# A two-layer hybrid backbone: modulation blocks at other places of VectorE's queue, three output-projection blocks with their pooled halves between the steps of the head norm, and the first expert pieces split after the mixer

## The diff under test

- Layer 0, first scan: levels 4 to 6 carry no modulation block; two stand ahead of the state updates, three after them. Second scan: levels 5 and 6 carry none; two stand ahead of the state updates, and the output blocks carry five instead of seven.
- The first three output blocks add up their pooled four of eight input tiles (`pool_part`) before, in the middle of and after the head norm's matmuls, and take the heads' four tiles last. Each of the eight blocks has a bank without a near predecessor; the norm's sums and its broadcast lie in other banks. Squares and sums go by token chunk instead of by head.
- Two of the four splits of VectorE that stood ahead of the head norm's reciprocal move in front of and between the output additions.
- Layer 1: the first four expert halves are split after the block loop, two ahead of the root of the next norm and two behind its modulation.

```diff
@@ -60,8 +60,8 @@
 ADA_SEQ += [(0, b) for b in range(2 * KT, ADA_BLKS)] + [(1, b) for b in range(ADA_BLKS)]
 ADA_N = len(ADA_SEQ)
 ADA_GATE1, ADA_MOD2 = ADA_FIRST + KT, ADA_FIRST + 3 * KT
-ADA_SCAN1 = ADA_FIRST + 3 + LEVELS
-ADA_WO = ADA_SCAN1 + LEVELS
+ADA_SCAN1 = ADA_FIRST + 3 + 4 + 2 + 3
+ADA_WO = ADA_SCAN1 + 5 + 2
 
 
 def ada_ring():
@@ -393,6 +393,9 @@
 
         outs_ch = [[0, 1, 2, 3], [2, 3]]
         order = [[0, 1, 2, 3], [1, 0, 3, 2]]
+        wo_bank = [B[i] for i in (2, 3, 4, 5, 0, 1, 2, 3)]
+        root_bank = [B[i] for i in (0, 1, 7, 6)]
+        WO_FIRST = 3
 
         def tiles(l):
             return [c * HEADS + hh for c in outs_ch[l] for hh in range(HEADS)]
@@ -735,12 +738,13 @@
                 pool_out(3)
                 his(NS)
 
-                act.wait_ge(o_ev[l][1], len(outs_ch[l]))
-                for hh in range(HEADS):
-                    nc.scalar.activation(sq_o[:, hh, c0:], o_t[:, hh, c0:], ACT.Square).then_inc(osq, 1)
-                act.wait_ge(oms, HEADS * l + HEADS)
+                for k, c in enumerate(outs_ch[l]):
+                    act.wait_ge(o_ev[l][1], k + 1)
+                    cc = slice(c * 128, (c + 1) * 128)
+                    nc.scalar.activation(sq_o[:, :, cc], o_t[:, :, cc], ACT.Square).then_inc(osq, 1)
+                act.wait_ge(oms, NCH * l + len(outs_ch[l]))
                 per_head = lambda ap: ap.rearrange("p (h c) -> p h c", h=HEADS)[:, :, c0 // 128:]
-                nc.scalar.activation(per_head(stat[:]), per_head(B[6][:, 0:HEADS * NCH]), ACT.Sqrt,
+                nc.scalar.activation(per_head(stat[:]), per_head(B[5][:, 0:HEADS * NCH]), ACT.Sqrt,
                                      bias=eps_t[:]).then_inc(orstd, 1)
                 for hh in range(HEADS):
                     act.wait_ge(a_f, HEADS * l + hh + 1)
@@ -748,8 +752,6 @@
                 base = S0[f"wo{l}"]
                 for j in range(8):
                     act.wait_ge(sub_used, base + j + 1)
-                    if l and j >= NS:
-                        mhi(j - NS)
                     his(1)
                     square(FFN[l], c0, j)
 
@@ -782,12 +784,16 @@
             for kt in range(KT):
                 square(MIX[1], 0, kt)
             mixer(1)
+            mhi(0)
+            mhi(1)
             root(FFN[1], CTX)
             table(ACT.Exp)
             for kt in range(KT):
                 act.wait_ge(hn_ready, KT * FFN[1] + kt + 1)
                 nc.scalar.activation(v32[:, kt, :], v32[:, kt, :], ACT.Identity,
                                      bias=mod[:, 1, 3 * KT + kt, 1:2]).then_inc(uh_ready, 1)
+            mhi(2)
+            mhi(3)
 
 
             act.wait_ge(rt_in, 1)
@@ -1078,7 +1084,7 @@
                     if L >= 4:
                         gate(l, 1, L - 4)
                     los(1)
-                    if l == 0:
+                    if l == 0 and L < 4:
                         ada(1)
 
                 scan(0, fill0)
@@ -1088,6 +1094,8 @@
                 def states(d):
 
                     T = tbuf(d, LEVELS)
+                    if l == 0:
+                        ada(2)
                     for g in range(3):
                         dve.wait_ge(st_mm, 3 * (2 * l + d) + g + 1)
                         bk = SB[(3, 0, 1)[g]]
@@ -1112,6 +1120,8 @@
 
                 states(0)
                 los(1)
+                if l == 0:
+                    ada(3)
                 dve.wait_ge(o_mm[l][0], len(outs_ch[l]))
                 dve.wait_ge(dve_step, link.n)
                 start(1)
@@ -1119,7 +1129,7 @@
                 def fill1(L):
 
                     los(min(1, S0[f"wo{l}"] - nxt[0]))
-                    if l == 0:
+                    if l == 0 and L < 5:
                         ada(1)
 
                 scan(1, fill1)
@@ -1128,12 +1138,15 @@
                 states(1)
                 pool_out(2)
                 pool_out(3)
+                los(1)
                 for k, c in enumerate(outs_ch[l]):
+                    if k == len(outs_ch[l]) // 2:
+                        los(1)
                     dve.wait_ge(o_mm[l][1], k + 1)
                     dve.wait_ge(o_ev[l][0], k + 1)
                     ov = o_t[:, :, c * 128:(c + 1) * 128]
                     tt(ov, ov, SB[c][:].rearrange("p (h n) -> p h n", h=HEADS), ALU.add).then_inc(o_ev[l][1], 1)
-                los(NS)
+                los(NS - 2)
 
                 def a_low(hh):
                     dve.wait_ge(a_hi, HEADS * l + hh + 1)
@@ -1147,7 +1160,7 @@
                 for hh in range(HEADS):
                     dve.wait_ge(obc, HEADS * l + hh + 1)
                     w = vec[:, V_HNW + HEADS * l + hh:V_HNW + HEADS * l + hh + 1]
-                    link(nc.vector.scalar_tensor_tensor(a32[:, hh, c0:], o_t[:, hh, c0:], w, B[2 + hh][:, c0:],
+                    link(nc.vector.scalar_tensor_tensor(a32[:, hh, c0:], o_t[:, hh, c0:], w, root_bank[hh][:, c0:],
                                                         ALU.mult, ALU.mult))
                     tt(a32[:, hh, c0:], a32[:, hh, c0:], sg[:, hh, c0:], ALU.mult).then_inc(a_f, 1)
                     if hh >= 1:
@@ -1157,15 +1170,12 @@
                     dve.wait_ge(ada_done, ADA_GATE1)
                 for kt in range(KT):
                     dve.wait_ge(sub_used, S0[f"wo{l}"] + kt + 1)
-                    gated(FFN[l], l, 2, kt, B[kt % 2][:], c0)
+                    gated(FFN[l], l, 2, kt, wo_bank[kt][:], c0)
                     los(1)
                     if l == 0 and ada_next[0] < ADA_MOD2:
                         ada(1)
-                    if l:
-                        if kt >= NS:
-                            mlo(kt - NS)
-                        if kt == 0:
-                            nc.vector.memset(y_row, 0.0).then_inc(y_zero, 1)
+                    if l and kt == 0:
+                        nc.vector.memset(y_row, 0.0).then_inc(y_zero, 1)
 
             mixer(0)
             gain_of(0, 1, 0, KT)
@@ -1208,6 +1218,8 @@
             mixer(1)
 
 
+            mlo(0)
+            mlo(1)
             stats(FFN[1], CTX)
             dve.wait_ge(bcast_mm, FFN[1] + 1)
             for kt in range(KT):
@@ -1216,6 +1228,8 @@
             nc.vector.memset(msil, 0.0).then_inc(mh_ready, 1)
             zero = lambda ap: nc.vector.tensor_scalar(ap, ones[:, 0:1].broadcast_to(ap.shape), 0.0, None, ALU.mult)
             zero(s_tok).then_inc(s_ev, 1)
+            mlo(2)
+            mlo(3)
 
             dve.wait_ge(rt_mm, 1)
             link(nc.vector.tensor_copy(r_log, B[0][:, 0:16]))
@@ -1685,27 +1699,42 @@
                 scan(0, fill0)
                 token_major(l, outs_ch[l], 2)
                 scan(1, fill1)
-                pe.wait_ge(o_ev[l][1], len(outs_ch[l]))
-                for hh in range(HEADS):
-                    pe.wait_ge(osq, HEADS * l + hh + 1)
-                    for c in outs_ch[l]:
-                        ins = mm(B[6][:, NCH * hh + c:NCH * hh + c + 1], sq_o[:, hh, c * 128:(c + 1) * 128], ones_hd[:, 0:1],
+                held = []
+
+                def pool_part(n_):
+
+                    held.append(take_sub())
+                    wh, wl = (w.rearrange("p (k n) -> p k n", k=KT) for w in wsub(held[n_]))
+                    for kt in range(HEADS, KT):
+                        mm3(wo_bank[n_][:, c0:], wh[:, kt], wl[:, kt], u_hi[:, kt, c0:], u_lo[:, kt, c0:], kt == HEADS, False)
+
+                pe.wait_ge(pool_lo, 4 * l + 4)
+                pool_part(0)
+                for k, c in enumerate(outs_ch[l]):
+                    pe.wait_ge(osq, NCH * l + k + 1)
+                    for hh in range(HEADS):
+                        ins = mm(B[5][:, NCH * hh + c:NCH * hh + c + 1], sq_o[:, hh, c * 128:(c + 1) * 128], ones_hd[:, 0:1],
                                  start=True, stop=True)
                     ins.then_inc(oms, 1)
-                pe.wait_ge(pool_lo, 4 * l + 4)
+                pool_part(1)
+                pe.wait_ge(odg, l + 1)
                 for hh in range(HEADS):
-                    pe.wait_ge(odg, l + 1)
                     for c in outs_ch[l]:
-                        ins = mm(B[2 + hh][:, c * 128:(c + 1) * 128],
+                        ins = mm(root_bank[hh][:, c * 128:(c + 1) * 128],
                                  stat[:, NCH * hh + c:NCH * hh + c + 1].broadcast_to((128, 128)), ident, start=True, stop=True)
                     ins.then_inc(obc, 1)
-
-                block_pair((B[0], B[1]), nxt[0], c0, (4, 5, 6, 7, 0, 1, 2, 3),
-                           lambda kt: pe.wait_ge(a_lo, HEADS * l + kt + 1) if kt < HEADS else None)
-                nxt[0] += 2
-                for j in range(2, 8):
-                    pe.wait_ge(h_ready, h_count(FFN[l], j - 2))
-                    block_fm(B[j % 2], c0)
+                pool_part(2)
+                for kt in range(HEADS):
+                    pe.wait_ge(a_lo, HEADS * l + kt + 1)
+                    for n_ in range(WO_FIRST):
```

(8 more changed lines are left out.)

## What the kernel has to compute

```python
def hgrn_readout(o, g, w):
    B, L = o.shape[:2]
    o = o * lax.rsqrt(jnp.mean(o * o, axis=-1, keepdims=True) + EPS) * w.reshape(HGRN_HEADS, HGRN_HEAD_DIM)
    return o.reshape(B, L, D_HGRN) * jax.nn.silu(g)
...
    for l in range(DEPTH):
        last = l == DEPTH - 1
        mod_l = (jax.nn.silu(c) @ w_ada[l] + b_ada[l]).reshape(B, N_ADA, 1, D)
        mod_c = (jax.nn.silu(c_ctx) @ w_ada[l] + b_ada[l]).reshape(N_ADA, 1, 1, D)
        u_lat = modulate(rms_norm(h_lat, norm_w[l, 0]), mod_l[:, 0], mod_l[:, 1])
        u_ctx = modulate(rms_norm(h_ctx, norm_w[l, 0]), mod_c[0], mod_c[1])
        z = (jnp.concatenate([u_ctx, u_lat], axis=1) @ w_in[l]).astype(f32)
        z_ctx, z_lat = z[:, :Lc], z[:, Lc:]
        a_ctx, a_lat = hgrn_mixer(z_ctx[..., :5 * D_HGRN], z_lat[..., :5 * D_HGRN],
                                  lower_bounds[l], hgrn_norm_w[l])
        pv_lat = z_lat[..., 5 * D_HGRN:].reshape(B, T, POOL_GROUPS, POOL_GROUP_DIM)
        p_lat = pool_mixer(pool_latent(pv_lat), w_pool[l], pool_scale[l])
        y_lat = jnp.concatenate([a_lat, p_lat], axis=-1) @ w_out[l]
        h_lat = h_lat + (mod_l[:, 2] * y_lat).astype(h_lat.dtype)
...
        if l % 2 == 0:
            y = swiglu(v, ffn_wg[l // 2], ffn_wu[l // 2], ffn_wd[l // 2])
        else:
            y = moe_swiglu(v, router_w[l // 2], moe_wg[l // 2], moe_wu[l // 2], moe_wd[l // 2])
```

## The kernel as it stood

| | |
|---|---|
| time, median of 3 | 1876.25 us (1874.22 to 1876.88) |
| profiled execution | 1882.15 us, span 1880.3 us |
| busy: TensorE (PE), its weight loads (PEld) | 96%, 80% |
| busy: VectorE (DVE), ScalarE (ACT), GpSimd (POOL) | 82%, 57%, 5% |
| chain that ended last | PE 88%, DVE 9%, issue 1%, ACT 1%, DMA 1%, POOL 1% |
| layer 0: scans; head norm; output projection | 91 to 246 us; 246 to 270; 270 to 309 |
| layer 1: head norm; output projection; norm and routing | 833 to 849 us; 849 to 868; 868 to 898 |
| experts, 898 to 1860 us | PE busy 959.92 of 962.00 us, DMA share 0.95 |

### One profiled run, no edit

One profiled execution on the slowest core, in us unless ns is written; L12 is line 12 of the kernel. 1 busy time (PEld: TensorE's weight loads), 2 busy tenths in 40 slices (PEclk: granted clock), 3 DMA queues, 4 the chain that ended last, 5 costly groups with the idle time before them and its releaser, 6 DMA issues.

```text
span 1880.3 us, 28808 instructions
## 1 busy us (share of the span) xinstructions
PE 1813.7 (96%) x10546; PEld 1502.5 (80%) x10546; DVE 1538.2 (82%) x1833; ACT 1070.3 (57%) x1256; POOL 95.9 (5%) x133
## 2 busy tenths in 40 slices
PE   9998998999999989988999999999999999999997
PEld 4877787888888878877888888888888888888876
DVE  5995968877758555575799999999999999999997
ACT  5422223222232242234788888888888888888875
POOL 0000101110100010002000000000000000000010
PEclk9999988999999989997999999999999999999998
DMA  7531342565645423235799999999999999999993
GB/s 297 200 113 57 129 148 90 202 201 191 202 167 179 135 72 108 96 113 195 297 379 363 393 373 381 372 363 396 375 373 378 361 409 361 376 382 364 399 392 141
DMA packets 76255, 494.73 MB, mean 263 GB/s; under 512 B 8593, under 2 KB 8849, under 8 KB 22673
## 3 DMA queue, kind: packets, MB, share of 16 engines
q1 hardware_dynamic: 61346, 438.60, 60.9%
q0 software_dynamic: 14832, 55.06, 8.6%
HBM read 485.76 MB, written 7.86 MB: 263 GB/s over the span
## 4 chain that ended last, share of the span: by engine, by line
PE 88%; DVE 9%; issue 1%; ACT 1%; DMA 1%; POOL 1%; DVEq 0%; ACTq 0%; SPq 0%; POOLq 0%
PE bank L1425 21%; PE bank L1427 20%; PE bank L1426 20%; PE bank L1874 5%; PE bank L1871 5%; PE bank L1872 5%; DVE arena L864 2%; DVE w_lo L855 1%; PE bank L1831 1%; DVE spill L935 1%; DVE arena L1074 1%; PE bank L1527 1%; PE bank L1597 1%; PE bank L1626 1%; PE bank L1576 1%
## 5 line engine op out<-in xcount | busy, mean ns | idle before, releaser
L864 DVE TENSOR_TENSOR w_lo<-raw,w_hi 128x1024 fp32r<-128x1024 f32 x452 | 546.0, 1231 | 53.6 <-ACT w_hi L563 35.5
L563 ACT ACTIVATE w_hi<-raw 128x1024 fp32r<-128x1024 f32 x452 | 472.2, 1062 | 95.6 <-PE bank L1427 78.2
L1425 PE MATMUL bank<-w_hi,u_hi 128*128 128x512 f32 x1008 | 401.0, 398 | 3.7 <-DVE w_lo L864 1.7
L1427 PE MATMUL bank<-w_hi,u_lo 128*128 128x512 f32 x1008 | 393.5, 390 | 0.0
L1426 PE MATMUL bank<-w_lo,u_hi 128*128 128x512 f32 x1008 | 392.8, 390 | 0.0
L1425 PE MATMUL bank<-u_hi,w_hi 128*128 128x512 f32 (+1 forms) x888 | 337.3, 380 | 11.3 <-DVE u_lo L905 6.1
L1426 PE MATMUL bank<-u_lo,w_hi 128*128 128x512 f32 (+1 forms) x888 | 334.3, 376 | 0.0
L1427 PE MATMUL bank<-u_hi,w_lo 128*128 128x512 f32 (+1 forms) x888 | 334.0, 376 | 0.0
L864 DVE TENSOR_TENSOR w_lo<-arena,w_hi 128x1024 fp32r<-128x1024 f32 x224 | 272.5, 1223 | 15.2 <-ACT w_hi L563 3.5
L563 ACT ACTIVATE w_hi<-arena 128x1024 fp32r<-128x1024 f32 x224 | 237.9, 1062 | 58.0 <-PE bank L1874 54.4
L550 ACT ACTIVATE w_hi<-raw 128x1024 fp32r<-128x1024 f32 x130 | 136.4, 1056 | 197.6 <-PE bank L1427 146.8
(11 more groups left out here) (200 smaller groups left out, 1650.2 us busy)
## 6 DMA issues: line engine op xcount, KB each, us to landing
raw<-in_ms SPq DMA_DIRECT2D x226, 1024.0 KB, 7.2
arena<-in_ms SPq DMA_DIRECT2D x112, 1024.0 KB, 7.2
raw<-in_ws SPq DMA_DIRECT2D x68, 1024.0 KB, 5.1
raw<-in_ada_t POOLq DMA_DIRECT2D x71, 512.0 KB, 4.1
arena<-in_ada_t POOLq DMA_DIRECT2D x9, 512.0 KB, 7.1
arena<-in_ada_p SPq DMA_DIRECT2D x4, 1024.0 KB, 12.0
arena<-in_ada_t SPq DMA_DIRECT2D x3, 1024.0 KB, 20.8
h<-in_xt SPq DMA_DIRECT2D x2, 1024.0 KB, 8.1
```

The costliest lines, as they stand in the source:

```text
L563: nc.scalar.activation(w_hi[:, (S0["moe"] + s) % NS, :], half_of(m_slot(n % NRM), s % 2, 0), ACT.Copy).then_inc(hi_done, 1)
L864: return nc.vector.tensor_tensor(out, a, b, op)
L1425: mm(out, lh, rh, start=start, stop=False)
L1427: return mm(out, ll, rh, start=False, stop=stop)
```

## On the chip

Faster: a run takes 0.89% less time than it did.

The changed kernel takes 1860.28 us (median of 4, 1858.67 to 1862.08), the kernel before 1876.57 us (median of 4): ratio 0.9911, 95% interval 0.9893 to 0.993. That is 16.3 us or 0.9% faster; 1861.0 had been forecast.

What follows compares the result with a forecast made beforehand. The prediction held nearly all time to be TensorE's, so only the two mixers' losses between matmuls could be won: 3.5 + 1 + 5.5 + 6 = 16 us off 1876.25 gives 1860.3; it said 1861.0, range 1854.0 to 1867.5.

Steps and rivals of the forecast that it cites:

- the slow case: Layer 0's output blocks: three half blocks holding three of four split buffers starve later blocks, adding 23 us, so 1883 us.
- the gain said for the second scan: Layer 0, second scan: two modulation blocks leave, two enter a 3 us hole with 5 us of work; 1 us won.
- Head norm and output projection of layer 0: Pooled halves fill TensorE's first idle, own banks end the residual wait, two blocks less relieve VectorE: 5.5 us won.
- Layer 1: Expert splits behind the squares, two of four splits off the head norm's reciprocal, blocks back to back: root 6 us earlier.
- First scan of layer 0: Last three levels' modulation blocks move into VectorE's idle before the state copy; 3.5 us of TensorE's 5.09 us idle returns.

## Afterwards

### Why the prediction was right, and where its steps were not

The forecast was 1861.0 us, from a sum of 16 us saved; measured were 16.3 us saved, 1860.28. The total was right, in part by luck, and the slow case (the three held blocks starve the later ones of split weights, 1883 us) did not occur: after the change no output block of TensorE waited for a split half. The parts of the sum were less good than the sum: the gain said for the second scan was a loss, two errors cancelled in the scans, and what TensorE's clock gives back was not in the sum at all.

**What made the kernel faster.** Modulation blocks (VectorE's dot products for later stages) left the places where VectorE set the pace: that is the largest part, 11.1 us. The new order of head norm and output blocks let TensorE work on in layer 1 and, once VectorE was relieved, in layer 0; and the expert splits no longer stand on weights in flight ahead of the next norm. With the modulation blocks alone put back the kernel took 1871.41 us, with the old norm and output order alone 1869.90, with the early expert splits alone 1864.17. These are 11.1, 9.6 and 3.9 us above the changed kernel, 24.6 in sum, more than the 16.3 that all bring together. The parts need each other, as the stages show:

- Head norm and output projection of layer 0, last head addition to last residual addition: 61.45 us before, 54.16 after. With the old order and five modulation blocks it takes 58.46. So the pooled halves and own banks are worth 4.3 us once two blocks have left VectorE. With the new order and seven blocks it takes 60.69 us in one kernel and 62.29 in another. These two differ only ahead of the first residual addition (23.85 and 25.45 us), where they run the same code, at mean granted clocks of 0.93 and 0.87. From the first to the last residual addition both take 36.84 us, and the kernel before 36.88. So with seven blocks the own banks win nothing: TensorE finishes its blocks earlier and then waits 6.2 us for the sums of the next norm.
- Layer 1, last head addition to the next norm's reciprocal: 38.66 us before, 30.81 after, 37.63 with only the expert splits late, 34.40 with only the order new. The late splits alone bring 1.0 us, behind the new order 3.6.

**First scan of layer 0: the mechanism was right, the size low.** Said was that three modulation blocks fewer would give 3.5 us of TensorE's 5.09 us idle back. All of it went, 5.1 us. A further 2.5 us came from the clock: behind the idle TensorE had been granted 0.50, its lower level of 1.2 GHz, for the twelve transposes and 0.80 on average for the projection matmuls behind them; without the idle it stayed at 1.00 (2.4 GHz), and the same work took 6.8 us instead of 9.3. The prediction had priced the idle and not what follows it. The Trainium skill, "TensorE: Matmul & The Clock Gate", Part 1, names these two levels for the gate, with the low one as default and activity releasing it. The rows agree: behind the idle the clock began at 0.50 and came back to 1.00 while TensorE worked.

**Second scan: said was a gain of 1 us, measured a loss of 3.4.** Two modulation blocks, 5 us of work, were put into a hole of 3 us ahead of the state copies. That VectorE would overrun was foreseen; it makes TensorE wait 3.60 us for the states. Not foreseen was the clock, 0.71 on average over the readout: 2.5 of the 3.4 us lie between the first readout product and the last head addition, 9.07 us instead of 6.56. With these two blocks taken out of there the wait was 1.55 us, the readout ran at 1.00, and the last head addition came 4.5 us earlier. With the blocks in place and the sums of squares moved to VectorE, the wait was 3.60 us again and the readout still ran at 1.00, in 6.56 us; so this fall of the clock does not come with every execution. The two errors in the scans cancel by luck: 4.5 us were said for both scans together, 4.4 measured.

**Head norm and output projection of layer 0: 5.5 us said, 7.3 measured, and the reason was half wrong.** The prediction counted a modulation block as two passes of 1.27 us. In this stage it costs 3.4: the residual additions follow each other after 5.37 us with a block and after 1.9 to 2.2 without. One microsecond of that is a standstill: while GpSimd adds up squares for 1.46 to 1.49 us, VectorE's first pass takes 2.31 us. With those sums moved to VectorE every pass took 1.28. The Trainium skill, "SBUF — State Buffer", "SBUF: two separate sides", calls the port pair of VectorE and GpSimd an exclusive lock, which a VectorE operation with two SBUF inputs and a GpSimd operation that reads SBUF take for a whole instruction; by that rule the pass waits for the sum. The trace agrees to about 0.2 us: a sum ran from 271.20 to 272.66 us, and the pass recorded from 271.43 ended at 273.74, 1.08 us behind the sum. So two blocks less give 6.5 us of the stage under the new order (54.16 against 60.69) and 3.0 under the old (58.46 against 61.45). Filling TensorE's idle ahead of the first residual addition, 2.2 of 24.57 us, brought 0.7 us, though three blocks instead of two are then done; the idle behind it lay in VectorE's shadow as long as VectorE had seven blocks.

**Layer 1: 6 us said, 7.85 measured.** The prediction put the transfers first: ScalarE's expert splits waiting 5.47 and 1.27 us for weights, with squares behind them. Undone alone, that part costs 3.9 us of time. The new order of the norm and the blocks is the larger one, 6.8 us of this stage: 3.4 ahead of the first residual addition (two splits of 1.2 us less before the reciprocal, pooled halves while it is made) and 3.4 behind it, one block of 2.9 us less to do. The clock is in the first of these, and the prediction had not counted it: before, TensorE waited 1.32 and 2.29 us in the head norm and worked at a mean granted clock of 0.78 over 15.58 us; after, it took 11.45 us without a wait at 1.00. With the old order alone put back it took 14.89 us at 0.77. Some is given back: the two expert splits that stand before the root hold the reciprocal until 852.21 us, though the root was done at 850.99, and TensorE's broadcast waits 2.8 us for it.

**What stays open.** The traces of before and after differ by 20.2 us, the medians by 16.3, whose interval reaches from 13 to 20 us. The execution of before that was profiled was a long one, 1882.15 us against a median of 1876.57; which stretch of it was long is not shown. Stretches of the same code differ between the traces, each time with the granted clock: 3.6 us ahead of the scans, 2.5 in the second readout, 1.6 in the head norm of layer 0. A stage difference of that size between two traces may be chance. That idle time caused the falls of the clock is argued from what stood ahead of them; for the idle of about 5 us in the first scan a run put it back and the fall came back with it; for the 3.60 us of the second readout the fall is missing in one trace of four.

### What to carry to other kernels

When work is moved into an idle place, compare its length with the hole that the trace shows there: five microseconds in a hole of three cost 4.5 us, an overrun of 2.0 us plus 2.5 from a clock that fell behind it in three executions of four. Find which engine paces a stage before filling another engine's idle time in it; here the new order of norm and blocks was worth 4.3 us of layer 0's output stage with VectorE relieved, and without that nothing between the first and the last residual addition. Work for a later stage that waits on transfers belongs behind this stage's last links in an in-order queue.

### What was not expected of the hardware

- An idle place of TensorE costs more than its length, but not each time. Behind 5.09 and 5.08 us of idle the twelve transposes took 2.79 us in both traces, instead of 1.47. The idle of 3.60 us before the second readout was followed by a fall to about 0.50 in the changed kernel and in the two with the old output order and with the early expert splits, but not with the sums on VectorE: same wait, 3.60 us, and the readout at 1.00. So about 2.5 us of such a stretch come and go with the execution.
- The granted clock also fell where TensorE had not stood still. In the new head norm of layer 0 it was busy for the whole stretch in every trace, and its clock fell during its sums, 32 matmuls of 128x1, or within 1 us behind them; the mean clock was 0.93 in three traces (23.85 to 23.88 us) and 0.87 in two (25.45 and 25.46 us). From 22 to 29 us of the span, busy without a gap, it had 0.51 in the changed kernel and 1.00 in the kernel with two blocks moved. What decides between them is not shown by any run.
- A VectorE pass over two SBUF inputs, 1.27 us alone, took 2.31 us when it fell upon a GpSimd addition of 1.46 us. GpSimd was busy for only 5% of the span, and its few additions slowed the engine that paced the stage.
